# Four seven-product pairs in the short convolution's input projection

### What is the reference?

```
def short_conv_mixer(xn, w_in, conv_w, w_out):
    proj = xn @ w_in                       # 1024 -> 3072: b, c, h
    b, c, h = jnp.split(proj, 3, axis=-1)
    u = causal_dwconv(c * h, conv_w)       # three taps along the positions
    return (b * u) @ w_out

def conv_ffn(xn, w_up, conv_w, w_down):    # w_up: 1024 -> 2 x 2816
    a, g = jnp.split(xn @ w_up, 2, axis=-1)
    return (jax.nn.silu(causal_dwconv(a, conv_w)) * g) @ w_down
```

### Which lines change?

Every second pair of ain from the fifth on is computed by seven products: pairs 4, 6, 8 and 10 of 12. The differences lie in the feed-forward's place of SBUF (ATH, AXD, ATL, AXG), free between down0 and up1. The loops over ain are written out on all engines, and the counters of the seven-product pairs get one more user (W_BASE, T_BASE). `wino` is renamed `seven`; `whole`, `hi_quarter` and `weight_sums` move out of `up`. The core of the diff:

```
+AIN_PAIRS = 4
+W_COUNT = {"up0": NWINO, "ain": AIN_PAIRS, "up1": NWINO, "up2": NWINO}
+W_BASE = {"up0": 0, "ain": NWINO, "up1": NWINO + AIN_PAIRS, "up2": 2 * NWINO + AIN_PAIRS}
+T_BASE = {"up0": 0, "ain": 1, "up1": 2, "up2": 3}
+    ATH = at("ATH", 32, [P, 4, HK, HM], F32R)
+    AXD = at("AXD", 48, [P, 4, HK, HM])
+    ATL = at("ATL", 48, [P, 4, HK, HM], F32R)
+    AXG = at("AXG", 64, [P, KB, S])
+    AMID = at("AMID", 80, [P, HM])
# POOL
-        los("ain", 6, 4)
+        up_lows("ain")
# ACT
-        with act.Fori(0, 2) as i:
-            for n in range(4):
-                for r in range(3):
-                    hi(U["ain"], 3 * n + r + AHEAD, i, 12)
-                act.wait_ge(a_ready, i * 4 + (n + 1))
-                A_(blk(AH, i * 4 + n), TA[:], ACT.Copy).then_inc(ah_ready, 1)
+            def a_high(m):
+                for j in (2 * m, 2 * m + 1):
+                    if j % 3 == 2:
+                        act.wait_ge(a_ready, j // 3 + 1)
+                        A_(AH[:, j // 3, :], TA[:], ACT.Copy).then_inc(ah_ready, 1)
+            whole(u0 + 3)
+            for k in range(KB):
+                A_(AXG[:, k, :], X[:, k, :], ACT.Identity, scale=col("ag0", k)).then_inc(xg_ready, 1)
+            whole(u0 + 4)
+            whole(u0 + 5)
+            diff_hi(0, 0)
+            diff_hi(1, 2)
+            a_high(1)
+            whole(u0 + 6)
+            diff_hi(2, 1)
+            diff_hi(3, 3)
+            whole(u0 + 7)
+            a_high(2)
+            for i in range(AIN_PAIRS):
...
+                hi_quarter(s1, 0, s1, 1).then_inc(w_hi, 1)
+                if i:
+                    act.wait_ge(unit_done, u - 2)
+                    hi_quarter(s3, 1, s3, 1).then_inc(hi_ready, 1)
...
+                if i:
+                    a_high(m - 2)
+                act.wait_ge(w_sum, 4 * w + 1)
+                hi_quarter(s1, 1, s1, 1).then_inc(w_hi, 1)
...
+                hi_quarter(s3, 0, s0, 1).then_inc(hi_ready, 1)
+                hi_quarter(s3, 1, s1, 0).then_inc(hi_ready, 1)
+                if i:
+                    a_high(m - 1)
+                act.wait_ge(w_prod, 3 * w + 1)
+                A_(FIRST, WP[1], ACT.Copy).then_inc(w_copy, 1)
...
# DVE
+            def scaled(j, src):
+                if j % 3 < 2:
+                    return v.tensor_tensor((TE, TD)[j % 3][:], src, SS[:], ALU.mult)
+                return v.tensor_tensor((UA, UU)[j % 2][:], src, SS[:], ALU.mult)
+            def mixed(j):
+                if j % 3 == 2:
+                    n, c = j // 3, (UA, UU)[j % 2]
+                    v.tensor_tensor(c[:], c[:], TD[:], ALU.mult)
+                    dve.drain()
+                    conv3(c, ("ac0", "ac1", "ac2"), n, None, -2)
+                    dve.drain()
+                    v.tensor_tensor(TA[:], TC[:], TE[:], ALU.mult).then_inc(a_ready, 1)
+                    v.scalar_tensor_tensor(out=X[:, n, :], in0=X[:, n, :], scalar=col("fin", n), in1=R[:],
+                                           op0=ALU.mult, op1=ALU.mult)
+                    dve.drain()
+            def plain(j):
+                dve.wait_ge(unit_done, U["ain"] + j + 1)
+                scaled(j, banks[j % 2][:]).then_inc(lin_free, 1)
+                dve.drain()
+                mixed(j)
...
+            plain(0)
+            dve.wait_ge(xg_ready, KB * T_BASE["ain"] + HK)
+            diff(0, b12, b11)
+            dve.wait_ge(xg_ready, KB * T_BASE["ain"] + KB)
+            diff(2, b22, b12)
+            plain(1)
+            plain(2)
+            diff(1, b22, AXD[:, 0, :, :])
+            dve.drain()
+            diff(3, b21, AXD[:, 1, :, :])
+            a_low(2)
+            diff_lo(0, 0)
+            diff_lo(1, 2)
+            plain(3)
+            plain(4)
+            diff_lo(2, 1)
+            diff_lo(3, 3)
+            plain(5)
+            a_low(5)
+            for i in range(AIN_PAIRS):
+                w = W_BASE["ain"] + i
+                j = 2 * (PAIR0 + 2 * i)
+                if i:
+                    pair_second(j - 3)
+                weight_sums("ain", w)
+                if i:
+                    a_low(j - 4)
+                    a_low(j - 3)
+                plain(j - 2)
+                plain(j - 1)
+                a_low(j - 2)
+                a_low(j - 1)
+                pair_first(w, j)
+            pair_second(j + 1)
+            a_low(j)
+            plain(j + 2)
+            plain(j + 3)
+            a_low(j + 3)
# PE
-        linear("ain", 2, 12, XH, XL, after("down0"), "down0", two=3)
+        linear("ain", 6, 4, XH, XL, after("down0"), "down0", two=3, sevens=True)
```

More of the change, by code:

```diff
@@ L672, in _ @@
         los("out", 2, 4)
-        up_lows("up0", 0)
+        up_lows("up0")
         los("down0", 2, 12)
-        los("ain", 6, 4)
+        up_lows("ain")
         los("aout", 2, 4)
-        up_lows("up1", 1)
+        up_lows("up1")
         los("down1", 2, 12)
@@ L962, in residual, with whole, hi_quarter @@
                 rstd(name, R[:], S, 1.0 / D)
+        def whole(u):
+            hi(u, 0, 0, 0)
+        def hi_quarter(s, h, s_raw, h_raw):
+            return A_(quarter(WH, s, h), quarter(RAW, s_raw, h_raw), ACT.Copy)
         def up(name, l, gain, fn):
@@ L1070, in _ @@
+        ain()
         residual("aout", 2, 4, 4, "fg1")
@@ L1779, in _, with ain, a_low, diff @@
         residual("down0", 2, 12, 4, "ag0")
[L1780 to L1785, removed]
-                dve.drain()
-                v.tensor_tensor(TA[:], TA[:], TD[:], ALU.mult)
+        def ain():
+            banks = LB[O["ain"] % 2], LB[(O["ain"] + 1) % 2]
+            def scaled(j, src):
[12 more added lines that the diff above has]
+                                           op0=ALU.mult, op1=ALU.mult)
+                    dve.drain()
+            def a_low(j):
+                if j % 3 == 2:
+                    dve.wait_ge(ah_ready, j // 3 + 1)
+                    v.tensor_tensor(AL[:, j // 3, :], TA[:], AH[:, j // 3, :].bitcast(F32), ALU.subtract)\
+                        .then_inc(al_ready, 1)
+                    dve.drain()
+            def plain(j):
+                dve.wait_ge(unit_done, U["ain"] + j + 1)
+                scaled(j, banks[j % 2][:]).then_inc(lin_free, 1)
+                dve.drain()
+                mixed(j)
+            def diff(t, a, b):
+                v.tensor_tensor(AXD[:, t, :, :], a, b, ALU.subtract).then_inc(x_diff, 1)
+            def diff_lo(c, t):
+                dve.wait_ge(xd_hi, 4 * T_BASE["ain"] + c + 1)
+                v.tensor_tensor(ATL[:, t, :, :], AXD[:, t, :, :], ATH[:, t, :, :].bitcast(F32), ALU.subtract)\
+                    .then_inc(xd_lo, 1)
+            def pair_first(w, j):
+                dve.wait_ge(w_copy, w + 1)
+                dve.wait_ge(w_prod, 3 * w + 2)
+                v.tensor_tensor(UA[:, 0:HM], WP[2], FIRST, ALU.add).then_inc(lin_free, 1)
+                dve.wait_ge(w_prod, 3 * w + 3)
+                v.tensor_tensor(RUN, WP[6], FIRST, ALU.add)
@@ L1795, in _, with pair_second @@
[L1795 to L1798 removed]
+                v.tensor_tensor(UA[:, HM:S], WP[3], AMID[:], ALU.add)
+                dve.drain()
+                scaled(j, UA[:])
+                dve.drain()
+                mixed(j)
+            def pair_second(j):
+                dve.wait_ge(unit_done, U["ain"] + j + 1)
+                v.tensor_tensor(RUN, WP[7], RUN, ALU.add)
+                dve.drain()
+                v.tensor_tensor(UU[:, 0:HM], WP[4], RUN, ALU.add)
+                v.tensor_tensor(UU[:, HM:S], WP[5], RUN, ALU.add).then_inc(lin_free, 1)
+                dve.drain()
+                scaled(j, UU[:])
+                dve.drain()
+                mixed(j)
@@ L2277, in linear @@
             body(0, True)
-            if wino_of is None:
+            if not sevens:
                 with pe.Fori(1, iters) as i:
@@ L2282, in linear @@
             body(1, False)
-            for n in range(NWINO):
+            for n in range(W_COUNT[name]):
                 m = PAIR0 + 2 * n
-                wino(name, wino_of, n)
+                seven(name, n)
                 for j in range(2):
@@ L2339, in _ @@
         linear("out", 2, 4, GH, GL, (mrg_lo, 4), two=KB - 1)
-        linear("up0", 11, 4, XH, XL, after("out"), "out", wino_of=0)
+        linear("up0", 11, 4, XH, XL, after("out"), "out", sevens=True)
         down("down0", 0)
-        linear("ain", 2, 12, XH, XL, after("down0"), "down0", two=3)
+        linear("ain", 6, 4, XH, XL, after("down0"), "down0", two=3, sevens=True)
         linear("aout", 2, 4, AH, AL, (al_ready, 0), two=KB - 1)
-        linear("up1", 11, 4, XH, XL, after("aout"), "aout", wino_of=1)
+        linear("up1", 11, 4, XH, XL, after("aout"), "aout", sevens=True)
         down("down1", 1)
@@ L2526, in _ @@
             bout(n, 0, KB)
-        linear("up2", 11, 4, XH, XL, after("bout"), "bout", two=3, wino_of=2)
+        linear("up2", 11, 4, XH, XL, after("bout"), "bout", two=3, sevens=True)
         down("down2", 2)
```

122 lines of the change are left out of this document (77 added, 45 removed).

### What did one profiled run look like?

The page is one execution under the profiler, slowest core; times in us unless marked ns, Lnnn a source line. Parts: engine busy times, 40 slices in busy tenths (PEclk is TensorE's granted clock), DMA queues, the critical chain, the costliest instruction groups (busy, mean ns, idle before and its releaser), DMA issues.

```text
span 2073.8 us, 31464 instructions
## 1 busy us (share of the span) xinstructions
PE 2063.9 (100%) x10848; PEld 1736.9 (84%) x10848; DVE 1178.4 (57%) x2027; ACT 889.6 (43%) x1544; POOL 1307.5 (63%) x1716
## 2 busy tenths in 40 slices
PE   9999999999999999999999999999999999999999
PEld 7788888888899888888888898888777778989887
DVE  6567574334677882233457777413477757687800
ACT  5544465323534353332253344324466655334421
POOL 8553346556587876645457888655554537787853
PEclk9999999999999999999999999999999999999999
DMA  6333222323323233233233333333322222333332
GB/s 234 118 106 114 63 67 83 96 82 122 92 82 109 95 107 111 88 94 101 89 93 98 96 103 107 104 104 102 102 82 82 82 62 82 105 99 102 105 105 75
DMA packets 62716, 204.34 MB, mean 99 GB/s; under 512 B 7056, under 2 KB 8720, under 8 KB 62576
## 3 DMA queue, kind: packets, MB, share of 16 engines
q1 hardware_dynamic: 60624, 201.54, 31.5%
q10 hardware_dynamic: 1952, 0.99, 0.2%
HBM read 199.42 MB, written 2.26 MB: 97 GB/s over the span
## 4 chain that ended last, share of the span: by engine, by line
PE 90%; DVE 6%; DVEq 1%; ACT 1%; issue 1%; DMA 0%; ACTq 0%; SPq 0%
PE bank L1989 21%; PE bank L1990 21%; PE bank L1991 21%; PE bank L2305 4%; PE bank L2304 4%; PE bank L2303 4%; DVE FL L1673 2%; PE bank L2398 1%; PE bank L2424 1%; PE bank L2410 1%; PE bank L2371 1%; PE bank L2373 1%; PE bank L2372 1%; PE bank L2455 1%; PE bank L2043 1%
## 5 line engine op out<-in xcount | busy, mean ns | idle before, releaser
L552 POOL TENSOR_TENSOR WL<-RAW,WH 128x256 fp32r<-128x256 f32 x992 | 778.2, 818 | 594.2 <-ACT WH L734 588.8
L586 POOL TENSOR_TENSOR WL<-RAW,WH 128x256 fp32r<-128x256 f32 x594 | 470.2, 827 | 106.4 <-ACT WH L989 104.5
L1989 PE MATMUL bank<-XH,WH 128*128 128x512 f32 x1256 | 493.6, 393 | 1.4 <-DVE bank L1666 0.6
L1990 PE MATMUL bank<-XL,WH 128*128 128x512 f32 x1256 | 489.3, 390 | 0.0
L1991 PE MATMUL bank<-XH,WL 128*128 128x512 f32 x1256 | 489.1, 389 | 0.0
L734 ACT ACTIVATE WH<-RAW 128x1024 fp32r<-128x1024 f32 (+1 forms) x258 | 258.8, 1011 | 221.5 <-PE bank L1991 194.6
L989 ACT ACTIVATE WH<-RAW 128x512 fp32r<-128x512 f32 x297 | 173.3, 625 | 314.9 <-PE bank L2305 137.3
L1989 PEld LDWEIGHTS bank<-XH,WH 128*128 128x128 f32 x1256 | 235.8, 188 | 53.5 <-issue 2.8
L1991 PEld LDWEIGHTS bank<-XH,WL 128*128 128x128 f32 x1256 | 235.8, 188 | 49.7
L1990 PEld LDWEIGHTS bank<-XL,WH 128*128 128x128 f32 x1256 | 236.0, 188 | 46.7
L1989 PE MATMUL bank<-FH,WH 128*128 128x512 f32 x528 | 206.1, 390 | 0.6 <-DVE FL L1673 0.5
(11 more groups left out here) (388 smaller groups left out, 3667.5 us busy)
## 6 DMA issues: line engine op xcount, KB each, us to landing
RAW<-in_w_up SPq DMA_DIRECT2D x132, 512.0 KB, 3.5
RAW<-in_w_att SPq DMA_DIRECT2D x50, 512.0 KB, 3.5
RAW<-in_w_down SPq DMA_DIRECT2D x48, 448.0 KB, 3.3
RAW<-in_w_down SPq DMA_DIRECT2D x24, 512.0 KB, 3.5
RAW<-in_w_ain SPq DMA_DIRECT2D x24, 512.0 KB, 3.5
RAW<-in_w_fa SPq DMA_DIRECT2D x24, 512.0 KB, 3.5
RAW<-in_w_mrg SPq DMA_DIRECT2D x15, 512.0 KB, 4.1
RAW<-in_w_mrg SPq DMA_DIRECT2D x24, 256.0 KB, 2.7
```

What stands on the lines that cost most here:

```text
L552: last = nc.gpsimd.tensor_tensor(WL[:, s, w], RAW[:, s, w], WH[:, s, w].bitcast(F32), ALU.subtract)
L586: last = nc.gpsimd.tensor_tensor(WL[:, s, w], RAW[:, s_raw, r], WH[:, s, w].bitcast(F32), ALU.subtract)
L1989: mm(dst[:, 0:width], WH[:, s, w], a, start=start and k == 0, stop=False)
L1990: mm(dst[:, 0:width], WH[:, s, w], b, start=False, stop=False)
```

### What were the times without the change?

| | us |
|---|---|
| median of 3 runs | 2075.4 (2075.2 to 2075.63) |
| the profiled execution | 2075.54 |
| its span, first to last instruction | 2073.8 |
| PE busy, share of the span | 2063.9, 100% |
| DVE, ACT, POOL busy | 1178.4, 889.6, 1307.5 |
| granted TensorE clock | 1.000 |

### What was predicted before the run?

PE was taken as busy over the whole span, so only fewer TensorE nanoseconds or new PE waits count. Waits of 7.6 us less 3.1 saved gave +4.5 us, a median of 2079.9, range 2076.2 to 2082.9.

### Faster or slower?

About level: a run takes 0.33% more time than it did.

| | before | after |
|---|---|---|
| median, us (7 runs each) | 2075.4 (2075.13 to 2075.63) | 2082.45 (2081.24 to 2083.02) |
| after / before | | 1.0033, 95% interval 1.0021 to 1.0044 |
| the profiled execution | 2075.54 | 2081.46 |
| its span | 2073.8 | 2079.5 |

The change costs 7.05 us; 4.5 were forecast. The seven runs of after lie on two levels: 2081.24, 2081.27 and 2081.46 with a mean granted clock of 1.000, and 2082.45 to 2083.02 (four runs) with 0.999. The median is on the upper level, the profiled execution on the lower.

The account below looks back on a forecast made before the run.

Parts of the forecast that it names:

- rival 4: DVE and POOL exclude each other in full, some +3 us on the forecast, 2082.9; chance 0.14.
- Saving: Ain's four pairs by seven products take 10.07 us instead of 10.88, plain pairs behind 0.03 longer: 3.1 us saved.
- A: Unit 3 of ain waits for DVE's reading of unit 1, behind the first two differences: 1.15 us with restart.
- B: Unit 5 of ain waits for DVE's reading of unit 3; list 14.03 us, partly slowed by POOL: 3.15 us with restart.
- C: Units 11 and 23 wait for DVE's in-order bank readings behind a convolution block: 0.9 and 1.4, together 2.3 us.
- D: Sixth product of the second seven waits for ACT's copy FIRST, held up by block 3: 0 to 1.3, taken 0.9.
- E: First seven: ACT waits for block 1 before the weights, so POOL's parts end late: 0 to 0.4, taken 0.1 us.
- At nothing: Costed at zero: ACT's scaled blocks and copies, DMAs, counters, place of the differences; written-out loops 0 to 0.5.
- all hidden: Rival: all waits hidden, only the saved products count, -3.1 us, 2072.3; chance 0.06.
- Not slower: Rival: POOL idle beside DVE's list, which is under 12 us; waits 3.5 us, +0.4 us, 2075.8; chance 0.22.
- Exclusion in full: Rival: each two-SBUF-source DVE instruction could lose up to a whole POOL subtraction, 0.70 us; 2082.9; chance 0.14.

Follow-up runs that it names:

- x8_better: Changed kernel with DVE's and ACT's lists in ain reordered throughout and another home for two tiles of units 14 and 15; 2072.55 us, 0.9985 of before.
- x5_pool_quiet: Changed kernel, but POOL makes only the first quarter of the low parts of ain's units 4 to 7; 2079.05 us, 1.0018 of before.
- x2_second: Changed kernel with the convolution of blocks 2 and 6 done after DVE reads the pair's second half, not before; 2083.98 us, 1.0035 of before.
- x3_first: Changed kernel, but ACT copies FIRST before it waits for the block of the convolution; 2082.72 us, 1.0034 of before.
- x9_again: Changed kernel unaltered, one more profiled execution; 2081.61 us.
- x10_again: Changed kernel unaltered, a second further profiled execution; 2082.97 us.
- x1_start: Changed kernel with ain's start reordered: DVE reads units 1 and 3 ahead of differences, ACT copies block 1 later; 2076.61 us, 1.0004 of before.
- x6_longer: Changed kernel with two unused additions on DVE before it reads unit 3; 2086.74 us, 1.0054 of before.
- x7_before_wait: Kernel before, without sevens in ain, with four unused DVE additions ahead of each loop trip's fourth result; 2085.37 us, 1.0046 of before.

### Why was the prediction right, and where it was short?

The sign and the mechanism of the waits were right, step by step; the size was short by 2.55 us. That splits into 1.04 of waits (8.67 - 7.6, less 0.03 on the saving), 0.4 that no term had (behind the waits, and outside the span), and 1.1 between the profiled execution and the median, which is the clock. That the median lies in the range is in part luck: 2082.9, its upper end, was rival 4's time, and what carried the median from 2081.3 to within 0.45 of it is another cause, the clock.

- **Saving, 3.1:** 3.13 in after, 2.9 as a time in x8_better.
- **A, 1.15 at unit 3:** 1.15. up2's stretch from ACT's copy to DVE's reading carries over unchanged.
- **B, list 14.03, 3.15 at unit 5:** 14.18 and 3.25. The choice of slowed rows for some of the instructions was decisive, and x5_pool_quiet shows it: with POOL at a quarter the list is 12.16, near the lower bound of 11.84. That the sum came within 0.15 is in part luck, though: from start to start the block took 5.28 (5.0 forecast), the differences 2.83 (3.1), the low part 1.32 (1.0) and the two low parts 3.18 (3.35), and these misses cancel.
- **C, 2.3 at units 11 and 23:** 1.23 + 1.49 = 2.72. The place and the releaser are as forecast (x2_second takes both waits away); unit 23 came within 0.1, unit 11 was taken too small (0.9). DVE of after ahead of unit 11: the next block's rescaling stands at 1.23, beside POOL, and I had counted that block as nearly alone.

```profile
951.14 1.23 DVE L1878 SCALAR_TENSOR_TENSOR X<-X,PAR,R 128x512 f32<-128x512 f32 x1
...
953.29 0.42 DVE L1930 TENSOR_TENSOR bank<-bank,SQ 128x256 f32<-128x256 f32 x1
```

- **D, 0.9 at the sixth product:** 1.44 with the restart, 1.34 without, just above the bound of 1.3. It is the term of the sum that was mis-sized most. The chain is the forecast one: DVE's product of block 3, ACT's copy of it, FIRST, PE. Order of time, DVE and ACT of after:

```profile
965.80 1.10 DVE L1877 TENSOR_TENSOR TA<-TC,TE 128x512 f32<-128x512 f32 x1
...
966.94 0.63 ACT L1081 ACTIVATE AHL<-TA 128x512 fp32r<-128x512 f32 x1 [6.02 <-DVE TA L1877]
967.47 0.36 ACT L1135 ACTIVATE SQ<-bank 128x256 f32<-128x256 f32 x1
```

  ACT stands idle 6.02 us for TA, and PE starts 0.06 after FIRST has ended. The later weights that the prediction set beside it had no part: in x3_first the sixth product starts without a wait. What the prediction missed is the second reader: with FIRST out of the way the next product waits for DVE's addition (x3_first), so that this wait is worth nothing to mend alone.
- **E, 0.1 in the first seven:** 0.11.
- **At nothing:** held, as far as the rows go. The third and fourth sevens show no wait, and x8_better has none at all.
- **The step that failed:** the sum turned waits into time one for one. A term is missing: behind a long wait PE may run at 1.2 GHz for a while. Granted clock 1.000 stood in all of before, in which ain never waits, so no row there had a price for it. It is 1.36 us between x9_again and x10_again, and it shows in four of the seven runs of after.

The rivals: all hidden (2072.3) fell at the first wait, but x8_better (2072.55) is that case with the order mended. Not slower (2075.8) needed a list under 12 us; even a quarter of POOL's work left 12.16. Exclusion in full (2082.9) lies nearer to the median than my 2079.9, and yet its price is not what happened: at a clock of 1.000 the time is 2081.3, and the list is 14.18 where that rival had some 15.3. What looks like it in the time is the clock.

The rule behind that rival is in the rows all the same. In after, a DVE instruction of 128x512 with two SBUF sources beside POOL took 0.41 to 0.58 us longer, and one with a source in PSUM no longer (0.68). Order of time, POOL: two subtractions of after, and one of before, the last of those that the 2.26 us row met:

```profile
910.44 0.73 POOL L562 TENSOR_TENSOR WL<-RAW,WH 128x256 fp32r<-128x256 f32 x1
...
914.25 1.72 POOL L562 TENSOR_TENSOR WL<-RAW,WH 128x256 fp32r<-128x256 f32 x1
```
```profile
907.19 0.74 POOL L552 TENSOR_TENSOR WL<-RAW,WH 128x256 fp32r<-128x256 f32 x1
```

They end at 911.17, 915.97 and 907.93. The DVE instructions that had started beside them end at 911.72 (910.45 + 1.27), 916.52 (915.29 + 1.23) and 908.47 (906.21 + 2.26), some 0.55 behind each time. So DVE stood until POOL was through and lost what was left of POOL's work: part of one subtraction in after, 1.57 us in before, where POOL's subtractions followed each other without a gap. POOL stood for DVE in the same way, 1.72 instead of 0.73 beside the second difference. What rival 4 took too high is how much of this falls into B: X's rescaling and the first difference started while POOL was idle (911.17 to 913.41) and took their own 0.74 and 1.23. The Trainium skill ("SBUF — State Buffer", Who interferes with whom) states exclusion of just this pair of kinds, with DMA and other engines apart; these rows agree.

### What carries over to other kernels?

Where a counter is raised in order, look at everything that stands in the reading engine's list ahead of each raise: a pattern that fits one stage (up2's 2.32 us behind a seven) waits in another whose list is longer, and a few lines moved, with one more tile, turned +7.05 us into -2.9. Price DVE's two-SBUF-source instructions by rows beside POOL, when POOL will be at work there, and look how much of POOL's work each of them meets. And mend such waits together: here x1_start made the wait of unit 11 0.5 us longer, x2_second that of the sixth product 1.6, and x3_first passed 1.22 of its 1.44 us on to the seventh.

### What did the runs show of the hardware?

- Behind a wait of PE of 3 us, with work without gaps before it, the granted clock went down to 1.2 GHz in some executions of one and the same kernel (x10_again) and not in others (x9_again); in the kernels with waits of 6.48 (x6_longer) and of 4.75 and 2.93 us (x7_before_wait) the mean clock was below 1.000 in all eight runs. Cost: 1.4 us for the first kind, by the two levels of after (means 2081.32 and 2082.74), some 1.7 in x6_longer: 5.4 more than after's lower level, of which 3.5 are the longer wait, and 0.2 not located.
- One run of x5_pool_quiet (2080.66), a kernel whose longest wait in ain is 1.4 us in the profile, also shows 0.999; no trace of that run exists, so where it lost its clock is open.
- DVE, in instructions of 128x512 with two SBUF sources, and POOL, in its subtractions, took turns: DVE's ended some 0.55 us behind the end of the POOL instruction it had met, with 0.69 alone.
- The first matmul of 512 columns behind a wait stands at 0.50 instead of 0.39 (0.79 to 0.80 at half the clock), and costs 0.11 each time at full clock.
